# Loads at the joints reordered, scores and attention begun later in their stages, value products three logits behind, rotation in three banks

## The chip, the cores and the metric

The kernel runs on all 8 cores of one Trainium2 chip. Each core works on one sequence of the batch, and no core waits for another. The time is device microseconds (us) of the slowest core. A core has five engines that run their own instruction streams in order: TensorE (PE, matmuls), VectorE (DVE), ScalarE (ACT), GpSimd (POOL) and SyncE (SP, which here only issues DMAs). They meet at semaphores.

## What is computed

A decoder of two layers on x of 2048 rows by 1024 columns per core. Layer 0 is retention and an MLP, layer 1 is indexer-selected sparse attention and an MLP.

```python
# layer 0: 4 heads, key width 256, value width 512, chunks of 128
q, k = rope(q, pos), rope(k, pos) * DK ** -0.5
scores = (qb @ kb.T) * decay_mask
o = scores @ vb + (qb * q_decay) @ state
x = x + (rmsnorm(o) * silu(g)) @ w_out
# layer 1: 8 query heads on 2 key/value heads, 8 indexer heads of width 64
score = sum_h relu(qi_h @ ki.T) * wi_h          # per query over all earlier keys
idx = top_k(score, 256)
x = x + softmax(q @ k[idx].T) @ v[idx] @ w_out
# after each: x = x + square(relu(rmsnorm(x) @ w_up)) @ w_down, inner width 4096
```

The kernel keeps the 256 keys of a query by a threshold that 16 rounds of bisection find, and adds a large negative number to the logits of the others.

## The kernel before

The program is a list of units (`make_plan`), and every engine walks the same list and emits its part of each unit; so the list is the order of work on each engine, and an engine that waits holds up everything behind it in the list. `merge` interleaves lists by a cost per unit, each between two fractions of a stretch (0.0 to 1.0), and `deal` spreads MLP units over a list of stages by a number for how long each stage needs.

**Retention** (about the first 800 us) goes head by head in 16 steps of 512 rows. Per step there are 4 `qk` units (two 128-row halves of q, then two of k, 8 matmuls each, line 716), two `rope` units (VectorE lines 1073 to 1080, GpSimd 1346 and 1349), a `ktr` transpose of the keys (725), and for each of 4 chunks a `v` and a `g` projection (737), the scores `s` (746), the state `st` (754) and the output `o` (762, 767). In the first steps first norms with their transposes `n2` (704) lie between them. `assign_banks` gives every product one of the 8 PSUM banks (2 KB per partition) from a ring: `q` holds banks 4 and 5 for `qk`, `pb` holds 6 and 7 for `n2` and `ktr`, `c` holds 0 to 3 for the rest. TensorE waits until the bank's last user is through. GpSimd issues the weight loads of a head (four DMAs, line 1312, `wq`, `wk`, `wv`, `wg`), SyncE loads x, the positions and the constants.

**Output and MLP.** `op` (777) multiplies the gated outputs, which SyncE has transposed from DRAM (`oT`, line 1523), with the output weights. Each MLP pass takes half of the rows (8 tiles of 128) and 8 groups of 512 inner columns: 8 `up` units (789), then 16 `dn` units (800), which VectorE adds to `xacc` (line 1129). `wl` units on GpSimd load `mlp_w_up` (1402) and `mlp_w_down` (1399) into slots ahead of use, `xm` on SyncE loads the residual rows, `ht` (1555) the transposed normed rows. In the last group each tile is stored (`xs`), normed for layer 1 (`n1`, `ns`, stored as `hn_dsa`), and reloaded transposed by `dt` (1605).

**Layer 1** is done in two halves of 8 query tiles, D0 and D1, beside MLP passes. A half begins with `sparse_proj`: per tile `dt`, the projection `pj` (811, 40 matmuls), the combination `pr` on GpSimd (1430 to 1445), and stores and transposes of the result (`kl`, `qd`). `dwin` (1421) loads its weights in five DMAs, `dp1` reloads eight rotation tables for the second half. Then come 6 stages over pairs of tiles: X are the indexer scores `ix` (824), B the bisection and its mask (ACT 997, VectorE 1258, mask transposed by `mt`), C the attention of the pair before, per key tile a logit `L` (831, 834), its exponent on ScalarE (1009) in one of four buffers, a value product `P` and a denominator (843, 845) in banks 6 and 7, then `ev` and the output product `oo` (854).

## Time and profile before

| what | value |
|---|---|
| median of 3 runs | 2682.86 us (2680.34 to 2833.58) |
| the profiled execution | 2683.59 us, span of its slowest core (core 1) 2682.0 us |
| spans of the 8 cores | 2660.5 to 2682.0 us |
| TensorE busy | 2099.8 us, 78% of the span |
| VectorE, GpSimd, ScalarE busy | 1380.7 us (51%), 1037.8 us (39%), 951.1 us (35%) |
| chain that ended last, by engine | PE 55%, DVE 10%, issue 10%, DMA 10%, ACT 5%, POOL 5% |

TensorE is the engine to follow: it is busy nearly four fifths of the span, and what is left is a sum of many waits, each with a releaser in the trace. The span is nearly the whole time of the execution (1.6 us lie outside).

### The profile page before, as it was taken

Reading aid. Unit: us, or ns where it says so; the run is one execution under the profiler, and the core shown is the slowest. Engines: PE = TensorE matmul, PEld = TensorE weight load, DVE = VectorE, ACT = ScalarE, POOL = GpSimd, SP = SyncE. Lnnn points to the kernel's source line nnn. Section 1 sums busy time; section 2 is a strip of 40 time slices with the busy share of each in tenths; the row PEclk is TensorE's granted clock in tenths of the full one; section 3 lists DMA queues with packets and bytes.
Section 4 is the critical chain, followed back from the end, with each engine's and each line's share of the span. In section 5 each row is a group of like instructions: output and inputs, shape, how many; then the busy total and the mean of one; then the engine's idle time right before and its main releaser. Section 6 shows DMA issues by size and latency. Waiting matters only on the chain.

```text
span 2682.0 us, 38388 instructions; the slowest of 8 cores (2660.5 to 2682.0 us)
## 1 busy us (share of the span) xinstructions
PE 2099.8 (78%) x9136; PEld 867.5 (32%) x9136; DVE 1380.7 (51%) x2300; ACT 951.1 (35%) x1866; POOL 1037.8 (39%) x1155
## 2 busy tenths in 40 slices
PE   3668888889775997596987764867888796678999
PEld 1223333334332443242332321322223232233444
DVE  3544444434323574365777612658987886313334
ACT  2333333423210121252444631322355465752111
POOL 3224343423222342376454112577656462001332
PEclk8789999989888999797988986877989898899999
DMA  7503231354969656545334277442323022137653
GB/s 174 103 11 48 48 51 29 66 122 137 171 166 131 122 82 143 133 101 101 72 72 91 54 135 214 114 89 46 52 53 67 21 60 49 28 90 150 126 81 93
DMA packets 262622, 247.74 MB, mean 92 GB/s; under 512 B 146576, under 2 KB 212496, under 8 KB 262160
## 3 DMA queue, kind: packets, MB, share of 16 engines
q0 software_dynamic: 81376, 96.77, 24.4%
q1 hardware_dynamic: 181040, 148.52, 20.6%
q8 instruction: 93, 1.52, 0.2%
q14 instruction: 113, 0.93, 0.1%
HBM read 243.18 MB, written 65.54 MB: 115 GB/s over the span
## 4 chain that ended last, share of the span: by engine, by line
PE 55%; DVE 10%; issue 10%; DMA 10%; ACT 5%; POOL 5%; SPq 3%; DVEq 1%; ACTq 0%; POOLq 0%
PE ps L800 12%; PE ps L789 11%; PE ps L737 6%; PE ps L811 4%; PE ps L716 4%; PE ps L777 4%; PE ps L854 3%; DMA arena<-mlp_w_up 2%; PE ps L843 2%; PE ps L831 2%; DMA arena<-og_ret 2%; POOL arena L1470 2%; PE ps L845 2%; SPq L1555 2%; PE ps L824 2%
## 5 line engine op out<-in xcount | busy, mean ns | idle before, releaser
L800 PE MATMUL ps<-arena 128*128 128x512 bf16 x2048 | 512.2, 402 | 86.2 <-DVE arena L1129 38.5
L789 PE MATMUL ps<-arena 128*128 128x512 bf16 x2048 | 480.7, 390 | 57.1 <-DMA arena<-mlp_w_up 30.1
L1129 DVE TENSOR_TENSOR arena<-arena,ps 128x512 f32<-128x512 f32 x512 | 337.7, 682 | 231.6 <-PE ps L800 228.6
L1413 POOL TENSOR_TENSOR arena<-arena 128x512 bf16<-128x512 f32 x256 | 272.1, 1068 | 442.6 <-ACT arena L931 431.0
L1470 POOL TENSOR_TENSOR arena<-arena 128x512 f32<-128x512 f32 (+3 forms) x280 | 309.6, 1106 | 229.8 <-DVE arena L1212 213.6
L931 ACT ACTIVATE arena<-ps 128x512 f32<-128x512 f32 x256 | 151.5, 594 | 582.3 <-PE ps L789 540.4
L800 PEld LDWEIGHTS ps<-arena 128*128 128x128 bf16 x2048 | 199.3, 101 | 353.6 <-issue 154.0
L789 PEld LDWEIGHTS ps<-arena 128*128 128x128 bf16 x2048 | 198.7, 100 | 313.0 <-issue 97.5
L737 PE MATMUL ps<-arena 128*128 128x512 bf16 x1024 | 250.1, 394 | 23.9 <-ACT arena L896 17.9
L1009 ACT ACTIVATE arena<-ps 128x512 bf16<-128x512 f32 x272 | 157.3, 592 | 207.9 <-PE ps L834 205.0
L1212 DVE TENSOR_SCALAR arena<-ps,arena 128x512 f32<-128x512 f32 (+3 forms) x280 | 181.6, 665 | 62.0 <-PE ps L824 33.2
L1326 POOL TENSOR_SCALAR arena<-arena 128x1 f32<-128x1 f32 x64 | 15.3, 239 | 462.9 <-ACT arena L875 461.5
L1059 DVE SCALAR_TENSOR_TENSOR arena<-arena 128x1024 bf16<-128x1024 f32 x64 | 90.7, 1417 | 182.0 <-POOL arena L1329 171.3
L716 PE MATMUL ps<-arena 128*128 128x512 bf16 x512 | 138.0, 419 | 52.6 <-DVE arena L1075 43.6
L997 ACT ACTIVATE arena<-arena 128x512 bf16<-128x512 f32 (+6 forms) x112 | 151.7, 1354 | 64.3 <-DVE arena L1243 63.6
L875 ACT ACTIVATE arena<-arena 128x1024 bf16<-128x1024 f32 x64 | 67.5, 1056 | 274.5 <-DVE arena L1119 140.4
L843 PE MATMUL ps<-arena 128*128 128x512 bf16 x272 | 107.9, 397 | 65.4 <-ACT arena L1009 48.4
L1258 DVE TENSOR_SCALAR_CACHE_REDUCE arena<-arena 128x384 bf16<-128x384 f32 (+6 forms) x112 | 157.3, 1404 | 2.4 <-DVE arena L1265 0.5
L811 PE MATMUL ps<-arena 128*128 128x512 bf16 (+1 forms) x640 | 120.6, 349 | 43.5 <-DMA arena<-hn_dsa 43.5
L777 PE MATMUL ps<-arena 128*128 128x512 bf16 x512 | 123.3, 401 | 38.8 <-DMA arena<-og_ret 36.5
L824 PE MATMUL ps<-arena 64*128 64x512 bf16 (+3 forms) x320 | 98.4, 375 | 70.4 <-DMA arena<-qd 36.8
L1367 POOL TENSOR_TENSOR arena<-arena 128x512 f32<-128x512 f32 x64 | 82.1, 1282 | 184.4 <-ACT arena L903 184.3
(115 smaller groups left out, 2561.7 us busy)
## 6 DMA issues: line engine op xcount, KB each, us to landing
arena<-mlp_w_up POOLq DMA_DIRECT2D x32, 1024.0 KB, 10.7
arena<-mlp_w_down POOLq DMA_DIRECT2D x32, 1024.0 KB, 9.0
xs<-arena SPq DMA_DIRECT2D x48, 512.0 KB, 3.0
arena<-xs SPq DMA_DIRECT2D x48, 512.0 KB, 9.0
arena<-x SPq DMA_DIRECT2D x32, 512.0 KB, 6.2
arena<-ret_w_in POOLq DMA_DIRECT2D x8, 1024.0 KB, 29.5
og_ret<-arena SPq DMA_DIRECT2D x64, 128.0 KB, 2.1
hn_m<-arena SPq DMA_DIRECT2D x32, 256.0 KB, 2.3
```

The costliest lines, as they stand in the source:

```text
L716: ins = pe.matmul(out=ps[bk][:], lhsT=wt[:, k, dti * 128:(dti + 1) * 128], rhs=b["hT"][:, k, tb * 512:(tb + 1) * 512], start=(k == 0), sto ...
L737: ins = pe.matmul(out=ps[bk][:], lhsT=b["hT"][:, k, c * 128:(c + 1) * 128], rhs=b["w%s%d" % (kind, h % 2)][:, k, :], start=(k == 0), stop= ...
L777: ins = pe.matmul(out=ps[bk][:], lhsT=b["oT%d" % (t % 2)][:, j, :], rhs=w[:, half * 512:(half + 1) * 512], start=(j == 0), stop=(j == 15))
L789: ins = pe.matmul(out=ps[bk][:], lhsT=wup[:, kk, j * 128:(j + 1) * 128], rhs=hT[:, kk, tb * 512:(tb + 1) * 512], start=(kk == 0), stop=(kk ...
L800: ins = pe.matmul(out=ps[bk][:], lhsT=b["uT"][:, j, t * 128:(t + 1) * 128], rhs=wdn[:, j, half * 512:(half + 1) * 512], start=(j == 0), st ...
L811: ins = pe.matmul(out=ps[bk][:, 0:c1 - c0], lhsT=b["hd%d" % (t % 2)][:, k, :], rhs=b["win"][:, k, c0:c1], start=(k == 0), stop=(k == KT - 1))
L843: pe.matmul(out=ps[6][:], lhsT=b["vtm"][:, kt, g * ADH:(g + 1) * ADH], rhs=b["eb%d" % (li % 4)], start=(kt == 0), stop=(kt == qt))
L1009: act.activation(out=b["eb%d" % (n % 4)], in_=ps[X.bank[(kind, n)][0]][:], func=AF.Exp, scale=ADH ** -0.5).then_inc(sem["l_a"], 1)
L1129: dve.tensor_tensor(out=xs, in0=xs, in1=ps[X.bank[(kind, n)][0]][:], op=ALU.add).then_inc(sem["dn_d"], 1)
L1212: dve.tensor_scalar(out=b["ri%d" % (r % 3)][:, 0:w], in0=src, scalar1=0.0, scalar2=b["wall"][:, qt, hi:hi + 1], op0=ALU.max, op1=ALU.mult) ...
L1413: pool.tensor_tensor(out=b["uT"][:, j, tb * 512:(tb + 1) * 512], in0=r, in1=r, op=ALU.mult).then_inc(sem["up_p"], 1)
L1470: pool.tensor_tensor(out=sc, in0=sc, in1=b["ri%d" % (r % 3)][:, 0:w], op=ALU.add).then_inc(sem["ix_p"], 1)
```

## The change

- **Rotation in three banks.** The ring `q` gets bank 7 beside 4 and 5; `pb` keeps bank 6 alone.
- **Start.** Of head 0's weights `wq` and `wk` are issued first, `wv` and `wg` only after the second norm; head 1's follow after norms 11 and 15, not 7. The positions come in four loads, each in front of the table that needs it.
- **End of retention.** `oT 15` stands ahead of the eight `xm` loads, which are spread over the second part of the output tail.
- **First MLP half.** The five `dwin` loads are spread over 0.4 to 0.9 of the stretch instead of standing together at 0.05 to 0.12; those for the second half are spread over the last stage of D0.
- **Between the halves.** `dp1` comes right after D0, ahead of `ht`. `dt` of the first two tiles stands inside the MLP's last group, two `ht` more behind it, and the MLP's units ahead of the first `pj` are six, not nine.
- **Stages.** The score-only stage counts 12 more of need, so `deal` gives it more MLP (18.5 in place of 4.3 us of its cost table in D0, 34.0 in place of 23.5 in D1), taken from the others. Its start at 0.45 has no other list beside it, only `qi` loads. Attention begins at 0.12 of a stage, not 0.07.
- **Value products** follow their logit by three (`LAG`), not two.

```diff
@@ attend_units
-    for i in range(len(seq) + 2):
+    for i in range(len(seq) + LAG):
         if i < len(seq):
             out.append(("L", qt) + seq[i])
-        if i >= 2:
-            out.append(("P", qt) + seq[i - 2])
-            if seq[i - 2][1] == nk - 1:
-                out.append(("ev", qt, seq[i - 2][0]))
+        if i >= LAG:
+            out.append(("P", qt) + seq[i - LAG])
+            if seq[i - LAG][1] == nk - 1:
+                out.append(("ev", qt, seq[i - LAG][0]))
@@ sparse_stages
-        streams = [(u, lo, 1.0) for u, lo in ((X, 0.0), (B, 0.0), (C, 0.07)) if u]
+        streams = [(u, lo, 1.0) for u, lo in ((X, 0.0 if m >= 0 else 0.45), (B, 0.0), (C, 0.12)) if u]
+        if m < 0:
+            need += 12.0
@@ make_plan
-    P.extend(merge((loads + tail, 0.0, 0.9), (m0a[:10], 0.0, 1.0)))
-    rest = m0a[10:]
-    P.extend(merge((rest, 0.0, 1.0), ([("dpos",), ("dwin", 0)], 0.05, 0.12),
+    first, m0a = m0a[:10], m0a[10:]
+    P.extend(merge((tail, 0.0, 0.9), (loads, 0.3, 1.0), (first, 0.0, 1.0)))
+    P.extend(merge((m0a, 0.0, 1.0), ([("dpos",)], 0.08, 0.1), ([("dwin", 0, i) for i in range(5)], 0.4, 0.9),
                    ([("dtab", i) for i in range(8)], 0.15, 0.95)))
...
-    P.extend([("ht", 1, 0, i) for i in range(HT)])
-    P.extend(m0b_t)
-    P.extend([("xm", 1, 0, t) for t in range(HT)] + [("dp1",)])
+    P.add("dp1")
+    P.extend([("ht", 1, 0, i) for i in range(4)])
+    early = []
+    for u in m0b_t:
+        early.append(u)
+        if u[0] == "ns" and u[2] in (HT + 1, HT + 2):
+            early.append(("dt", u[2] - 1))
+        if u[0] == "ns" and u[2] in (HT + 4, HT + 5, HT + 6, HT + 7):
+            early.append(("ht", 1, 0, u[2] - HT))
+    P.extend(early)
+    P.extend([("xm", 1, 0, t) for t in range(HT)])
...
-    P.extend(m1a[:9])
-    P.extend(deal(m1a[9:], D1))
+    P.extend(m1a[:6])
+    P.extend(deal(m1a[6:], D1))
@@ assign_banks
-    rings = {"all": list(range(8)), "pb": [6, 7], "q": [4, 5], "c": [0, 1, 2, 3], "six": list(range(6))}
+    rings = {"all": list(range(8)), "pb": [6], "q": [4, 5, 7], "c": [0, 1, 2, 3], "six": list(range(6))}
@@ pool_program
-            if n == 7:
-                load_ret(1)
+            if n == 1:
+                load_ret(0, 1)
+            elif n in (11, 15):
+                load_ret(1, n // 4 - 2)
```

**The rotation's banks, TensorE, a step of retention.** The rows name the bank (ps) and the semaphores waited for. `L716` (727 after the change) is a half of the projection; with `wk1` it is of the keys. The two query halves before these rows are in ps4 and ps5 in both. Before:

```order
L762 MATMUL ps0<-arena,sT2 128x512 [waits st_d,s_d,v_a]
L767 MATMUL ps0<-arena 128x512 [waits sb_a]
L767 MATMUL ps0<-arena 128x512
L737 MATMUL ps1<-arena 128x512 [waits s_d,wv1]
L737 MATMUL ps1<-arena 128x512 x7
L716 MATMUL ps4<-arena 128x512 [waits rope_d,wk1]
L716 MATMUL ps4<-arena 128x512 x7
L737 MATMUL ps2<-arena 128x512 [waits st_d,wg1]
```

After:

```order
L773 MATMUL ps0<-arena,sT2 128x512 [waits st_d,s_d,v_a]
L778 MATMUL ps0<-arena 128x512 [waits sb_a]
L778 MATMUL ps0<-arena 128x512
L748 MATMUL ps1<-arena 128x512 [waits s_d,wv1]
L748 MATMUL ps1<-arena 128x512 x7
L727 MATMUL ps7<-arena 128x512 [waits rope_d,wk1]
L727 MATMUL ps7<-arena 128x512 x7
L748 MATMUL ps2<-arena 128x512 [waits st_d,wg1]
```

The order is the same. The first key half no longer takes the bank of the first query half, whose rotation stands just ahead of it, but one that an older rotation freed.

**SyncE where retention ends.** `DMA_TRANSPOSE arena<-og_ret` is `oT`, `arena<-xs` is `xm`, `xs<-arena` and `hn_m<-arena` are the stores of a finished tile. Before:

```order
L1523 DMA_TRANSPOSE arena<-og_ret 128x16x128
L1483 DMA xs<-arena 128x1024
L1483 DMA hn_m<-arena 128x1024
L1483 DMA arena<-x 128x1024
L1483 DMA arena<-xs 128x1024 x8
L1523 DMA_TRANSPOSE arena<-og_ret 128x16x128
L1483 DMA xs<-arena 128x1024
L1483 DMA hn_m<-arena 128x1024
```

After:

```order
L1494 DMA arena<-x 128x1024
L1540 DMA_TRANSPOSE arena<-og_ret 128x16x128
L1494 DMA arena<-xs 128x1024 x2
L1494 DMA xs<-arena 128x1024
L1494 DMA hn_m<-arena 128x1024
L1494 DMA arena<-xs 128x1024 x5
L1494 DMA xs<-arena 128x1024
L1494 DMA hn_m<-arena 128x1024
L1494 DMA arena<-xs 128x1024
```

The last transpose no longer stands behind the eight loads; the stores of the last two tiles now stand among them.

**SyncE between the halves of layer 1.** `tb_` are the tables of `dp1`, `arena<-hn_m` is `ht`, `arena<-hn_dsa` is `dt`. Before, the end of the MLP's last group and what follows (the eight `ht` stand ahead of the group):

```order
L1483 DMA xs<-arena 128x1024
L1483 DMA hn_dsa<-arena 128x1024
L1483 DMA arena<-xs 128x1024 x8
L1483 DMA arena<-tb_Tqs 128x1024
L1483 DMA arena<-tb_Tqc 128x1024
L1483 DMA arena<-tb_Tks 128x1024
L1483 DMA arena<-tb_Tkc 128x1024
L1483 DMA arena<-tb_Tis 128x512
L1483 DMA arena<-tb_Tic 128x512
L1483 DMA arena<-tb_Tjs 128x512
L1483 DMA arena<-tb_Tjc 128x512
L1605 DMA_TRANSPOSE arena<-hn_dsa 128x8x128 x4
```

After, from the last two tables on, with the first three of the group's eight tiles:

```order
L1494 DMA arena<-tb_Tjs 128x512
L1494 DMA arena<-tb_Tjc 128x512
L1572 DMA_TRANSPOSE arena<-hn_m 128x8x128 x4
L1494 DMA xs<-arena 128x1024
L1494 DMA hn_dsa<-arena 128x1024
L1494 DMA xs<-arena 128x1024
L1494 DMA hn_dsa<-arena 128x1024
L1622 DMA_TRANSPOSE arena<-hn_dsa 128x8x128
L1494 DMA xs<-arena 128x1024
L1494 DMA hn_dsa<-arena 128x1024
L1622 DMA_TRANSPOSE arena<-hn_dsa 128x8x128
```

The tables and four `ht` now come before the group, and the first two `dt` are issued while its tiles are still being finished; the eight `xm` come after it.

## Rows read from the trace of the kernel before

**Rows 1.** Busy time by stretch, core 1: each engine, then granted clock, DMA share, GB/s

```profile
core 1: us, PE busy (x) PEld busy (x) DVE busy (x) ACT busy (x) POOL busy (x), PEclk, DMA share, GB/s
...
201.00:530.00 329.00, 280.51 (x1321) 123.53 (x1320) 134.39 (x234) 130.84 (x250) 137.75 (x171) 0.97 0.27 45
...
1205.00:1605.00 400.00, 310.51 (x1260) 118.96 (x1260) 235.05 (x470) 175.55 (x373) 159.13 (x175) 0.88 0.46 86
...
1779.00:2440.00 661.00, 518.36 (x2024) 186.00 (x2024) 440.76 (x691) 320.92 (x560) 301.65 (x289) 0.89 0.27 54
```

**Rows 2.** Waits over the whole span: who waited for whom, total, times, longest

```profile
PE ps L843 <- ACT arena L1009: 48.4, 17, 14.1
...
PE ps L716 <- DVE arena L1075: 43.6, 15, 6.2
PE ps L811 <- DMA arena<-hn_dsa: 43.5, 2, 36.8
...
PE ps L831 <- DMA arena<-arena: 37.3, 5, 15.1
```

**Rows 3.** TensorE: waits from 67 to 201 us; timeline (start, duration, what, [idle before, releaser])

```profile
PE ps L716 <- DVE arena L1075: 15.3, 3, 6.2
...
294.97 3.21 PE L716 MATMUL ps<-arena 128*128 128x512 bf16 x8 [2.71 <-DVE arena L1075]
297.98 2.29 PE L737 MATMUL ps<-arena 128*128 128x512 bf16 x8
300.11 0.27 PE L746 MATMUL ps<-arena 128*128 128x128 bf16 x2
```

**Rows 4.** Timeline, ScalarE, the copies behind two transposes in retention

```profile
111.59 1.92 ACT L880 COPY arena<-ps 128x1024 bf16<-128x1024 bf16 x2
```

**Rows 5.** Timeline, TensorE, the start: its two waits for retention weights

```profile
37.41 6.25 PE L716 MATMUL ps<-arena 128*128 128x512 bf16 x16 [7.22 <-DMA arena<-ret_w_in]
...
49.40 3.40 PE L737 MATMUL ps<-arena 128*128 128x512 bf16 x8 [4.01 <-DMA arena<-ret_w_in]
```

**Rows 6.** Timeline, TensorE, from retention's end on; last, a row of the chain of waits

```profile
778.99 5.81 PE L777 MATMUL ps<-arena 128*128 128x512 bf16 x16 [11.23 <-DMA arena<-og_ret]
...
824.42 15.65 PE L789 MATMUL ps<-arena 128*128 128x512 bf16 x64 [15.44 <-DMA arena<-mlp_w_up]
...
874.89 16.01 PE L789 MATMUL ps<-arena 128*128 128x512 bf16 x64 [14.69 <-DMA arena<-mlp_w_up]
...
904.71 13.81 PE ps L789 x64
```

**Rows 7.** Timeline, SyncE's queue, the same stretch: eight residual loads, the transpose behind them

```profile
757.75 5.60 SPq L1483 DMA_DIRECT2D arena<-xs  x8
763.55 13.13 SPq L1523 DMA_TRANSPOSE arena<-og_ret  x1
```

**Rows 8.** Chain of waits, then the page's DMA issues (KB each, median us to landing): mlp_w_up

```profile
837.41 37.34 DMA arena<-mlp_w_up
...
arena<-mlp_w_up POOLq DMA_DIRECT2D x32, 1024.0 KB, 10.7
```

**Rows 9.** Timeline, TensorE then SyncE's queue, between the two halves of layer 1

```profile
1687.88 9.06 PE L811 MATMUL ps<-arena 128*128 128x512 bf16 x40 [36.78 <-DMA arena<-hn_dsa]
...
1605.06 11.66 SPq L1555 DMA_TRANSPOSE arena<-hn_m  x8
...
1650.45 0.33 SPq L1483 DMA_DIRECT2D hn_dsa<-arena  x1
...
1660.22 7.45 SPq L1483 DMA_DIRECT2D arena<-tb_Tjs  x1
...
1670.90 27.38 SPq L1605 DMA_TRANSPOSE arena<-hn_dsa  x3
```

**Rows 10.** Timeline, SyncE's queue: the first and the last of eight qd stores of half 1

```profile
1709.71 0.34 SPq L1483 DMA_DIRECT2D qd<-arena  x1
...
1773.13 0.34 SPq L1483 DMA_DIRECT2D qd<-arena  x1
```

More of the change, by code:

```diff
@@ L47 @@
 ACT_HEADS = ()
+LAG = 3
 class Plan:
@@ L288, in score_units, with sparse_proj @@
     return [("ix", qt, kb, hi) for kb in range(nkb) for hi in range(IH)]
-def sparse_proj(H):
+def sparse_proj(H, first):
     t0 = H * HT
-    out = [("dt", t0), ("dt", t0 + 1)]
+    out = [("dt", t0), ("dt", t0 + 1)] if first else []
     for t in range(t0, t0 + HT):
@@ L1415, in pool_program @@
         elif kind == "dwin":
[L1416 to L1423 removed]
+            wait_all(pool, X, "sel0" if key[0] else "ret")
+            c0, c1 = CB[key[1]]
+            pool.dma_start(out=b["win"][:, :, c0:c1],
+                           in_=I["dsa_w_in"][0][:, c0:c1].rearrange("(k p) f -> p k f", p=128)
+                           ).then_inc(sem["w_in"], 16)
         elif kind == "pr":
```

36 lines of the change are left out of this document (17 added, 19 removed).

## Prediction

> **What bounds the kernel now.** I read the busy times by stretch first. TensorE leads in every stretch, 280.5 of 329 us in the steady part of retention, 310.5 of 400 in the first half of layer 1, 518.4 of 661 in the second, and no other engine is near its own limit over a whole stretch [rows 1]. So the time is TensorE's work plus its idle time. The totals of waits say who ends that idle time: rotation in VectorE (43.6 us, 15 times), transposed rows for the sparse projection (43.5 us, one wait of 36.8), exponents (48.4 us, 17 times), masks (37.3 us, 5 times) [rows 2]. Then the timelines of these places, since a wait is worth its length only where what released it can come sooner.
>
> The clock belongs to the price. Where nothing waits, 64 matmuls of 512 columns take 13.81 us [rows 6], 8 of them 1.73. After a wait of 2.71 us the next two such groups take 3.01 and 2.13 us from start to start (294.97, 297.98, 300.11) [rows 3]: 5.14 less 3.45, or 1.7 us more, and the stretch has a granted clock of 0.97, between the levels of 1.2 and 2.4 GHz [rows 1]. The wait and its half-speed tail leave together.
>
> **The change, part by part.** The sum is made against the profiled execution, 2683.6 us (span 2682.0), 0.7 us over the median of the three runs.
>
> *Rotation in three banks.* The key projection now takes bank 7, freed a rotation ago, so TensorE runs on for 1.73 us while VectorE rotates, and when the next half wants bank 4 or 5 the rotation is over. All 15 waits should go. The early ones (three between 67 and 201 us, 15.3 us together [rows 3]) lie among first norms that ScalarE and VectorE do in series, so of them I take 10. The other twelve are 43.6 - 15.3 = 28.3 us, plus 1.7 us of slow clock, which I take for nine of them, since some will be too short for it, 15.3: 43.6. Cost on the other side: `n2` has one bank. Where two stood back to back, the second now waits for the copy of the first, half of 1.92 us [rows 4] and what ScalarE has ahead of it; 3 us in all. Net -50; bounds -25 (half of the waits return as waits on scores, states or gates) and -58.
>
> *Start.* TensorE waits 7.22 us for `wk` and 4.01 us for `wg` [rows 5], with four loads in flight from the first microsecond. The first wait should go, the second can shrink only as far as the loads' sum does, which loses 0.75 MB of positions out of some 9.5 MB written. Between 0 and -11.2; I take -5, since `wv` and `wg` start later and their wait takes back part of `wk`'s. Head 1's loads move into an idle time of the queues and are needed only at the next head: 0.
>
> *End of retention.* The last transpose was held 13.13 us behind eight loads [rows 7], and TensorE waited 11.23 us for it; its next 16 matmuls took 5.81 us instead of 13.81 / 4 = 3.45 [rows 6]. In front of the loads it goes out at once. That is -13.6, less 1.6 for what is left of its landing: -12 (0 to -13.6). The `xm` tiles come 10 us later, but the first `dn` needs only the first of them. The wait of 15.44 us for the second `mlp_w_up` [rows 6] stays: that load may start only when retention's last store has landed, and moves with it.
>
> *`dwin` spread.* Its five loads stood in GpSimd's queue just ahead of the third `mlp_w_up`, which therefore took 37.34 us to land against a median of 10.7 [rows 8], and TensorE stood 14.69 us, then ran 16.01 us where 13.81 is usual [rows 6]. Without them it lands in time: -16.9. Later each `dwin` piece stands in front of one weight load; at (37.34 - 10.7) / 5, about 5 us each; TensorE waited for no weights in the groups that follow, so their lead hides most of it. I take +3 (all of it in front of four loads would be 21): -14 (+4 to -17).
>
> *Between the halves.* TensorE stood 36.78 us until 1687.88 [rows 9]. The two `dt` were issued last, at 1670.90, behind the eight `xm` and eight tables, whose queue was so full that one table took 7.45 us to issue [rows 9]. Now they are issued with the norms of the third and fourth tile and are there when the MLP group ends. What is late next is the last `ht`: six `up` stand ahead of `pj 8`, two of them need it, and it is issued after the last norm's store, at 1650.45 before [rows 9]. But the tables now stand ahead of the group. Before, `ht` held SyncE 11.66 us from 1605.06 [rows 9]; eight loads of 4 MB held a transpose 13.13 us [rows 7], so 3 MB hold the first `ht` some 10 us, and three more take 4.4. The group's first store comes about 5 us later, and its pace per tile (add, square, root, scale in turn) is no faster. So the last norm's store at 1656, `ht` landed at 1661, two `up` at half speed (6.9 us), `pj 8` at about 1668: 20 us earlier, of which the two `up` left for later cost little, since TensorE is idle anyway until the scores. From `pj 8` on the length of the projection is GpSimd's: eight `qd` stores in steps of (1773.13 - 1709.71) / 7 = 9.06 us [rows 10] against 7.17 us of TensorE. So the 20 us carry through to the first score. -20 (0 to -28).
>
> The Trainium skill (DMA: Bandwidth & Descriptors, section on queues, rings and completion order) says that each DMA engine consumes the descriptors of one queue in ring order. Taken alone it speaks against this edit: each store behind the tables waits for all their 3 MB, and by the held transpose of rows 7 the group would start 10 us later, not 5, and the edit give 15 us. The row of 7.45 us shows the backing up; no row shows it behind tables alone.
>
> *Stages.* The mask waits are 37.3 us in 5; the longest, 15.1 us [rows 2], is in D0's last stage, where nothing else is left to run, and stays. For the others the later start of C gives some slack: -5 with what a third logit hides of exponents (0 to -20; the longest exponent wait, 14.1 us [rows 2], comes from ScalarE being held by the bisection, which neither edit touches). The score-only stage gets 14.2 and 10.5 us more MLP. That only moves TensorE's work: in D0 the first `ix` stands at the head of its stage as before, because 0.45 has nothing to stand against, so its wait for `qd` stays. 0, from -8 to +12.
>
> Sum: -50 - 5 - 12 - 14 - 20 - 5 + 0 = -106. 2683.6 - 106 = 2577.6, so **2578 us**, 3.9% less.
>
> **Rivals.**
> 1. *The rotation's waits move.* VectorE, ScalarE and GpSimd form a ring of waits with TensorE in retention; if what is behind `qk` is as late as the rotation, only 15 of the 50 us come: 2578 + 35 = 2613. For it: the products of states and outputs wait for the same three engines. Against: VectorE is busy 134 of 329 us there [rows 1].
> 2. *Joints limited by bytes.* The same megabytes move through the same queues; transposes, `xm` and weights still collide, one place further on, and start, tail, `dwin` and half joint give 15 together instead of 51: 2614. For it: the 15.44 us wait that stays. Against: the queues' share is 0.27 in the neighbouring stretch [rows 1].
> 3. *Both*, and then no difference by 2%: 2578 + 35 + 36 = 2649. It needs that waits on data come back elsewhere at two thirds of their size.
> 4. *Slower: the third logit collides with the four exponent buffers.* ScalarE writes exponent n only after product n-4. If that product now stands late, each of 272 logits waits for one more exponent. Its price is up to 0.6 us each, 163 us: 2741. It decides from 106 / 272 = 0.39 us per logit on. Against: product n-4 stands ahead of logit n in TensorE's order before and after, so it is done when ScalarE can start.
>
> **How the numbers follow.** The forecast's case 0.60, 2545 to 2605; rival 1 0.13; rival 2 0.10; rival 3 0.13; rival 4 or another order in the stages that costs more than all else gives 0.04. Measurement of this kernel tells about 2% (54 us) from no change. Faster by over 2% is under 2629: the forecast, rivals 1 and 2, 0.83. Within 2%: rival 3, 0.13. Slower by over 2%: 0.04. If every term gave its far bound, 58 + 11 + 14 + 17 + 28 + 20 + 8 = 156, the time would be 2528. The range leaves out that corner and rivals 3 and 4: 2538 to 2632.
>
> **What would show it.** Right: no wait of `qk` on the rotation over 1 us and a granted clock near 1.00 in steady retention; one weight wait of some 15 us, not two, after retention; no `og_ret` wait for tile 15; `pj 8` some 20 us after the last `dn` of its group at most, and the eight projections still 9.06 us apart. Wrong: state or gate waits in place of the rotation's; `mlp_w_up` landing in over 20 us at each `dwin`; the first `xs` of the joint group over 15 us behind its `dn`; D0 or D1 longer than now from their first score on; exponent waits over 50 us in total.

## The result and the profile after

The changed kernel takes 2587.57 us (median of 3 runs, 2586.99 to 2827.02), the kernel before 2682.86: a ratio of 0.9648 with a 95% interval of 0.9607 to 0.969, so 95 us less. Some executions fall into a slower state of the chip, which all ratios here leave out and medians of runs do not. The profiled execution has a span of 2585.4 us on core 2, with spans of 2562.4 to 2585.4 over the cores. The forecast was 2578 and its range 2538 to 2632. Line numbers below are 11 or more higher than before: L716 (`qk`) is L727, L789 (`up`) L800, L800 (`dn`) L811, L811 (`pj`) L822, L824 (`ix`) L835, L831 (logits) L842, L843 (value products) L854, L1129 (`xacc`) L1140, L1483 L1494, L1555 (`ht`) L1572. The experiments' kernels shift them by a few more.

The view of busy time by stretch, the same 279 us of steady retention before and after, columns as in [rows 1]:

```profile
201.00:480.00 279.00, 237.34 (x1110) 104.03 (x1109) 114.81 (x200) 109.34 (x209) 117.83 (x145) 0.96 0.26 43
```

```profile
201.00:480.00 279.00, 255.21 (x1255) 115.71 (x1256) 126.10 (x220) 122.40 (x233) 130.71 (x164) 1.00 0.29 51
```

The granted clock is 1.00 where it was 0.96, and 1255 matmuls fit where 1110 did, with TensorE busy for 255 of 279 us. Next the waits over the whole span, which answer [rows 2] (who waited for whom, total, times, longest):

```profile
PE ps L811 <- DVE arena L1140: 50.4, 14, 11.5
PE ps L835 <- DMA arena<-qd: 41.0, 2, 23.6
PE ps L842 <- DMA arena<-arena: 33.3, 4, 14.3
PE ps L811 <- DMA arena<-mlp_w_down: 32.6, 4, 23.1
PE ps L854 <- ACT arena L1020: 30.9, 15, 15.4
...
PE ps L800 <- DMA arena<-hn_m: 24.8, 2, 16.9
```

The rotation's wait has left the list. Exponents stand at 30.9 us, masks at 33.3 in 4. The 36.8 us wait for `hn_dsa` is gone too; 16.9 us for an `hn_m` load and 11.5 for VectorE took its place. The places themselves, on TensorE's timeline:

```profile
41.77 5.28 PE L727 MATMUL ps<-arena 128*128 128x512 bf16 x16 [11.57 <-DMA arena<-ret_w_in]
...
52.22 3.44 PE L748 MATMUL ps<-arena 128*128 128x512 bf16 x8 [3.18 <-DMA arena<-ret_w_in]
...
759.46 16.88 PE L800 MATMUL ps<-arena 128*128 128x512 bf16 x64 [16.57 <-DMA arena<-mlp_w_up]
...
1024.22 1.87 PE L811 MATMUL ps<-arena 128*128 128x512 bf16 x4 [23.11 <-DMA arena<-mlp_w_down]
1036.46 4.00 PE L822 MATMUL ps<-arena 128*128 128x512 bf16 x9 [10.38 <-DMA arena<-hn_dsa]
...
1548.53 3.57 PE L811 MATMUL ps<-arena 128*128 128x512 bf16 x8 [11.47 <-DVE arena L1140]
...
1579.35 6.18 PE L800 MATMUL ps<-arena 128*128 128x512 bf16 x16 [16.91 <-DMA arena<-hn_m]
...
1676.63 0.81 PE L835 MATMUL ps<-arena 64*128 64x512 bf16 x2 [23.65 <-DMA arena<-qd]
```

The first two rows answer [rows 5] and are later, not earlier. There is one long wait for `mlp_w_up` and not two, and none for tile 15's `og_ret` [rows 6]. `pj 8` now begins 6 us after the row at 1579.35, at 1585.4, instead of 1687.88 [rows 9]. SyncE's queue between the halves:

```profile
1528.46 11.35 SPq L1572 DMA_TRANSPOSE arena<-hn_m  x4
1539.91 0.53 SPq L1494 DMA_DIRECT2D xs<-arena  x1
...
1573.94 1.55 SPq L1572 DMA_TRANSPOSE arena<-hn_m  x1
...
1605.81 0.34 SPq L1494 DMA_DIRECT2D qd<-arena  x1
...
1669.22 0.34 SPq L1494 DMA_DIRECT2D qd<-arena  x1
```

The first four `ht` held the queue 11.35 us behind the tables, so the group's first store left at 1539.91. The last `ht` was issued at 1573.94. The eight `qd` stores are (1669.22 - 1605.81) / 7 = 9.06 us apart, as before [rows 10].

One core's landmarks differ from another's by some us, so the account is made over all eight. For each core I took the start of five TensorE products from its timeline, each where its wait ends, and the end of the span: the first output product (wait for `og_ret`), the first `w_up` product after it (wait of over 8 us), the `down` product that waits for `w_down` at the first joint, and the first scores of both halves (waits for `qd`, called score 0 and score 1). The table has the median over eight cores of the time from each to the next, and of the whole span.

```
                             to op   to w_up  to w_down  to score 0  to score 1  to end    span
before                       543.4    277.1     268.8      120.8       561.4     897.9   2672.4
changed                      497.2    261.8     261.8      119.7       528.9     901.0   2571.4
changed, banks as before     547.1    267.6     258.2      119.8       530.0     906.1   2628.5
before, three banks          496.8    269.3     267.8      121.5       562.3     898.7   2619.9
changed, dwin in one block   499.4    260.4     274.3      120.2       527.5     903.9   2584.6
changed, old half joint      497.9    263.9     259.6      119.6       556.4     896.4   2594.6
changed, old tail            496.0    268.0     255.8      120.3       529.3     904.5   2573.3
changed, old stages          496.7    260.0     257.8      121.4       537.6     897.4   2575.2
changed, two logits          496.4    261.5     258.9      120.3       529.4     906.8   2575.9
changed, weights at once     496.2    261.4     259.2      120.4       530.9     906.0   2575.5
changed, positions at once   495.4    260.8     255.5      119.8       529.0     904.5   2566.8
new order, second joint      496.5    263.4     260.2      120.6       527.8     901.3   2569.8
new order, both joints       493.1    258.9          354.1             531.3     906.3   2546.9
new order, first joint       495.1    260.2          350.8             534.3     906.7   2547.8
```

Columns where an edit touches nothing show the spread of such a median: 255.5 to 261.8, 119.6 to 121.4, 901.0 to 906.1. So in the column to `w_down` and in the last one a difference of under 6 us is nothing, in the others one of under 4. The last three rows reorder the joints further; where `w_down` is no longer waited for, two columns are one. From before to changed the columns give 46.2 + 15.3 + 7.0 + 1.1 + 32.5 - 3.1 = 99 us, and the spans 101. What counts as moved work can be counted too: from score 1 to the end TensorE loads weights 3079 or 3080 times on each core before, 3107 or 3108 times in the changed kernel, 3087 or 3088 with the old half joint and 3099 or 3100 with the old stages. So 28 matmuls more stand behind score 1, 20 by the joint and 8 by the stages; at the 13.81 us that 64 of them take at full clock [rows 6] that is 6 us.

### The profile page after: what moved, and what is told of

It is laid out like the page before. It is cut to its first block, busy times and chain, and to the rows that moved or that the text cites. A ratio compares the mean times of both kernels' runs of the same rounds, so it can differ in the third digit from the quotient of the medians.

```text
span 2585.4 us, 38486 instructions; the slowest of 8 cores (2562.4 to 2585.4 us)
## 1 busy us (share of the span) xinstructions
PE 2066.1 (80%) x9136; PEld 860.9 (33%) x9136; DVE 1373.6 (53%) x2300; ACT 949.2 (37%) x1866; POOL 1037.6 (40%) x1155
## 4 chain that ended last, share of the span: by engine, by line
PE 54%; DVE 12%; issue 10%; DMA 9%; ACT 6%; POOL 4%; SPq 3%; DVEq 1%; ACTq 0%; POOLq 0%
PE ps L800 13%; PE ps L811 11%; PE ps L748 7%; PE ps L788 4%; PE ps L727 4%; PE ps L822 3%; PE ps L865 2%; PE ps L854 2%; DMA arena<-mlp_w_up 2%; PE ps L842 2%; SPq L1572 2%; PE ps L856 2%; PE ps L845 2%; DVE arena L1140 2%; ACT arena L1008 2%
## 5 line engine op out<-in xcount | busy, mean ns | idle before, releaser
L811 PE MATMUL ps<-arena 128*128 128x512 bf16 x2048 | 502.6, 395 | 106.1 <-DVE arena L1140 50.4
L800 PE MATMUL ps<-arena 128*128 128x512 bf16 x2048 | 479.9, 390 | 60.6 <-DMA arena<-hn_m 24.8
L1140 DVE TENSOR_TENSOR arena<-arena,ps 128x512 f32<-128x512 f32 x512 | 337.7, 682 | 247.3 <-PE ps L811 238.2
L1481 POOL TENSOR_TENSOR arena<-arena 128x512 f32<-128x512 f32 (+3 forms) x280 | 310.1, 1108 | 247.1 <-DVE arena L1223 227.4
L811 PEld LDWEIGHTS ps<-arena 128*128 128x128 bf16 x2048 | 196.2, 100 | 365.3 <-issue 162.8
L800 PEld LDWEIGHTS ps<-arena 128*128 128x128 bf16 x2048 | 199.0, 100 | 315.7 <-issue 99.7
L748 PE MATMUL ps<-arena 128*128 128x512 bf16 x1024 | 246.0, 390 | 24.4 <-ACT arena L907 16.1
L1223 DVE TENSOR_SCALAR arena<-ps,arena 128x512 f32<-128x512 f32 (+3 forms) x280 | 181.4, 664 | 48.7 <-PE ps L835 26.2
L835 PE MATMUL ps<-arena 64*128 64x512 bf16 (+3 forms) x320 | 101.8, 372 | 75.9 <-DMA arena<-qd 41.0
L748 PEld LDWEIGHTS ps<-arena 128*128 128x128 bf16 x1024 | 101.0, 100 | 153.1 <-issue 42.2
L842 PE MATMUL ps<-arena 128*128 128x512 bf16 x272 | 112.1, 412 | 49.6 <-DMA arena<-arena 33.3
L854 PE MATMUL ps<-arena 128*128 128x512 bf16 x272 | 107.0, 393 | 50.2 <-ACT arena L1020 30.9
L788 PE MATMUL ps<-arena 128*128 128x512 bf16 x512 | 121.1, 396 | 25.8 <-DMA arena<-og_ret 24.8
```

Source lines behind the costliest of these rows:

```text
L748: ins = pe.matmul(out=ps[bk][:], lhsT=b["hT"][:, k, c * 128:(c + 1) * 128], rhs=b["w%s%d" % (kind, h % 2)][:, k, :], start=(k == 0), stop= ...
L788: ins = pe.matmul(out=ps[bk][:], lhsT=b["oT%d" % (t % 2)][:, j, :], rhs=w[:, half * 512:(half + 1) * 512], start=(j == 0), stop=(j == 15))
L800: ins = pe.matmul(out=ps[bk][:], lhsT=wup[:, kk, j * 128:(j + 1) * 128], rhs=hT[:, kk, tb * 512:(tb + 1) * 512], start=(kk == 0), stop=(kk ...
L811: ins = pe.matmul(out=ps[bk][:], lhsT=b["uT"][:, j, t * 128:(t + 1) * 128], rhs=wdn[:, j, half * 512:(half + 1) * 512], start=(j == 0), st ...
L842: pe.matmul(out=ps[bk][:], lhsT=b["kT"][:, g, kt * 128:(kt + 1) * 128], rhs=b["qTr%d" % (qt % 3)][:, 4 * g:4 * g + 4, :].rearrange("p h q ...
L854: pe.matmul(out=ps[6][:], lhsT=b["vtm"][:, kt, g * ADH:(g + 1) * ADH], rhs=b["eb%d" % (li % 4)], start=(kt == 0), stop=(kt == qt))
```

## Experiments

### Rotation: two runs

The changed kernel with the banks as before:

```diff
-    rings = {"all": list(range(8)), "pb": [6], "q": [4, 5, 7], "c": [0, 1, 2, 3], "six": list(range(6))}
+    rings = {"all": list(range(8)), "pb": [6, 7], "q": [4, 5], "c": [0, 1, 2, 3], "six": list(range(6))}
```

> The changed kernel with the rotation's banks as before (ring q with banks 4 and 5, ring pb with 6 and 7), all else as changed. Theory: the waits of the projection on the rotation come back, some 15 with 40 to 45 us together, and the granted clock of steady retention falls to about 0.97; time 2588 + 50 = 2638 us (2628 to 2645). Rival, the waits had only moved to the states and scores: 2588 + 15 = 2603 us, and the new waits on states and scores in the changed kernel shrink here by what the rotation's grow.

And the kernel before with this line alone the other way round:

> The kernel before with the rotation's three banks alone. Theory, the term stands by itself: 2683 - 50 = 2633 us (2627 to 2640), with no wait of the projection on the rotation over 1 us. Rival, it pays only together with the new loads of the start (head 1's weights out of the way of x): 2683 - 25 = 2658 us.

Measured: 2646.47 us, ratio 0.9816 (0.9777 to 0.9855), and 2637.22 us, ratio 0.9786 (0.9754 to 0.9818). The three banks alone bring (1 - 0.9786) x 2694 = 58 us; taken from the changed kernel they cost (0.9816 - 0.9648) x 2694 = 45. By column: 49.9 or 46.6 us up to the first output product and 5.8 or 7.8 us behind it, where the last heads of retention lie. Waits over the whole span and clock of the changed kernel with two banks, and one product of its timeline:

```profile
PE ps L727 <- DVE arena L1086: 43.8, 15, 6.3
PE ps L765 <- DVE arena L1110: 11.8, 12, 3.1
...
201.00:480.00 279.00, 237.24 (x1108) 104.09 (x1106) 114.58 (x199) 108.70 (x208) 118.06 (x145) 0.96 0.26 43
...
185.12 4.96 PE L748 MATMUL ps<-arena 128*128 128x512 bf16 x16 [8.94 <-ACT arena L907]
```

In the changed kernel that product, and the waits of the states (L765) and of a gate projection (L748) for the scores' copies:

```profile
PE ps L765 <- DVE arena L1110: 11.8, 12, 3.1
PE ps L748 <- DVE sT L1100: 3.8, 2, 2.0
...
175.26 5.09 PE L748 MATMUL ps<-arena 128*128 128x512 bf16 x16 [7.97 <-ACT arena L907]
```

So the rotation's waits and the clock of 0.96 come back together, in the same 279 us that hold 1108 instead of 1255 matmuls. The waits of the states are the same with two and three banks, 11.8 us; of the 43.8 us only the 3.8 of row L748 turn up on the scores' copies, which settles the rival of the first expectation; that of the second, half the gain without the new start, falls with the 58 us. By the product at 175.26 us 185.12 - 175.26 = 9.9 us are won, net of what is new there. A wait for ScalarE's copies after transposes is new with three banks, too. It is in both kernels that have them (the first line is the kernel before with three banks, the second the changed one), and in the two-bank kernels no `n2` waits for them. That is the price of the one bank of `n2`, and all three waits stand before 160 us:

```profile
PE ps L704 <- ACT arena L880: 5.1, 3, 1.9
```

```profile
PE ps L715 <- ACT arena L891: 5.1, 3, 1.9
```

### `dwin`

```diff
-    P.extend(merge((m0a, 0.0, 1.0), ([("dpos",)], 0.08, 0.1), ([("dwin", 0, i) for i in range(5)], 0.4, 0.9),
+    P.extend(merge((m0a, 0.0, 1.0), ([("dpos",)], 0.08, 0.1), ([("dwin", 0, i) for i in range(5)], 0.09, 0.0901),
```

> The changed kernel with the five dwin loads of the first half together again in front of the third mlp_w_up. Theory, queue order: the second weight wait (some 15 us) comes back, and the small waits that the spread loads cost later (some 4 us) go: 2588 + 10 = 2598 us. Rival, bytes: the spread loads cost later what they give here, 2588 us within 3.

Measured: 2610.06 us, ratio 0.9686 (0.9644 to 0.9729), which does not separate it from 0.9648. The column to `w_down` does: 274.3 against 255.5 to 261.8 in the nine other runs that have the changed kernel's `dwin` and first joint. GpSimd's queue and then TensorE, in the run:

```profile
772.77 0.94 POOL L1432 DMA_DIRECT2D arena<-dsa_w_in  x1 [0.31 <-issue]
...
778.50 0.87 POOL L1432 DMA_DIRECT2D arena<-dsa_w_in  x1 [0.59 <-issue]
779.39 0.87 POOL L1416 DMA_DIRECT2D arena<-mlp_w_up  x1
...
814.84 5.52 PE L800 MATMUL ps<-arena 128*128 128x512 bf16 x16 [11.49 <-DMA arena<-mlp_w_up]
```

The third `w_up` is issued right behind the five loads and TensorE waits 11.49 us for it. The block does not stand exactly where the kernel before had it, which may be why this column is 6 us longer here than there (268.8). The edit is therefore worth between 268.8 - 258.9 = 10 us and 274.3 - 258.9 = 15 us, where 258.9 is the median of those nine, and the first theory holds. What the spread pieces cost is a new, short wait for weights, which six of the eight cores of the changed kernel have some 120 us behind their first `w_up` product (median of all eight 2.7 us) and which is gone in this run. On the changed kernel's timeline:

```profile
882.28 16.91 PE L800 MATMUL ps<-arena 128*128 128x512 bf16 x64 [2.92 <-DMA arena<-mlp_w_up]
```

With 16.91 us for 64 matmuls instead of 13.81 that is about 6 us on this core.

### Between the halves

The loads, the tables and the order of the second joint as before, with the tables behind the `xm`, `dt` as part of the projections and nine MLP units ahead of them instead of six:

```diff
-    P.add("dp1")
-    P.extend([("ht", 1, 0, i) for i in range(4)])
...
+    P.extend([("ht", 1, 0, i) for i in range(HT)])
+    P.extend(m0b_t)
+    P.extend([("xm", 1, 0, t) for t in range(HT)] + [("dp1",)])
-    D1 = [(sparse_proj(1, False), 75.0)] + [(u, nd) for u, nd in sparse_stages(1)]
+    D1 = [(sparse_proj(1, True), 75.0)] + [(u, nd) for u, nd in sparse_stages(1)]
...
-    P.extend(m1a[:6])
-    P.extend(deal(m1a[6:], D1))
+    P.extend(m1a[:9])
+    P.extend(deal(m1a[9:], D1))
```

> The changed kernel with the joint between the halves of layer 1 as before: eight ht ahead of the MLP group, xm and tables ahead of dt, nine MLP units ahead of the first projection. Theory: a wait of some 37 us in front of the first projection of half 1 comes back, that of 17 us on the last ht and the 11 us in the group shrink: 2588 + 22 = 2610 us (2605 to 2615). Rival, the tables in front of the group's stores give back most of it: 2588 + 5 = 2593 us.

Measured: 2614.18 us, ratio 0.9692 (0.9652 to 0.9732). The wait is back, on TensorE's timeline:

```profile
1619.77 1.86 PE L814 MATMUL ps<-arena 128*128 128x512 bf16 x4 [29.53 <-DMA arena<-hn_dsa]
```

The column to score 1 is 27.5 us longer, but the one behind it is 5 to 10 us shorter. The view by stretch, from the second half's first score to the last joint, changed kernel and this run:

```profile
core 2: us, PE busy (x) PEld busy (x) DVE busy (x) ACT busy (x) POOL busy (x), PEclk, DMA share, GB/s
1676.63:2365.15 688.52, 536.18 (x2117) 194.29 (x2117) 451.13 (x709) 321.89 (x564) 307.74 (x293) 0.89 0.30 57
```

```profile
1712.84:2392.16 679.32, 524.87 (x2056) 192.36 (x2098) 446.23 (x704) 322.10 (x564) 307.90 (x293) 0.89 0.30 58
```

Some matmul records are missing from the second row, so the weight loads (second pair) are compared: the changed kernel has 19 more of them there, 20 up to the end, and the stretch is 9.2 us longer. The MLP units that no longer stand ahead of the projections are done later, where TensorE is the bound. What the joint gives in the end is 27.5 us less 5 to 10, some 20; the whole, (0.9692 - 0.9648) x 2694 = 12 us, has an interval wider than the difference.

### Retention's tail

```diff
-    P.extend(merge((tail, 0.0, 0.9), (loads, 0.3, 1.0), (first, 0.0, 1.0)))
+    P.extend(merge((loads + tail, 0.0, 0.9), (first, 0.0, 1.0)))
```

> The changed kernel with one edit: at the end of the retention half the eight loads of x for the MLP stand ahead of the tail's og_ret loads on SyncE's queue again. Over the eight cores the stretch from the first output product to the first w_up product has a median of 277.1 us before, 267.6 with everything changed but the banks, 269.3 with the three banks alone and 261.8 in the changed kernel. Theory Q (the tail's transposed loads wait behind these eight loads): one wait for og_ret of 10 to 13 us is back after 700 us, and the stretch is 7 to 12 us longer, 269 to 274 us. Theory B (the wait went because the third bank shifted the tail's products): the stretch stays at 262 us and the time of the whole at 0.965 of the one before.

Measured: 2603.64 us, ratio 0.9682 (0.9654 to 0.9709). The wait is back, and the next one, for `w_up`, is shorter than the 16.57 us of the changed kernel:

```profile
728.43 5.72 PE L788 MATMUL ps<-arena 128*128 128x512 bf16 x16 [9.29 <-DMA arena<-og_ret]
...
770.89 4.34 PE L800 MATMUL ps<-arena 128*128 128x512 bf16 x13 [12.56 <-DMA arena<-mlp_w_up]
```

The column to `w_up` is 268.0 instead of 261.8: 6 us, a little under what theory Q expected. Over the eight cores the wait for `og_ret` has a median of 8.5 us, and the wait for `w_up` one of 13.1, against 16.9 in the changed kernel: of the 8.5 us and some 2 of slow products, 4 return in the next wait.

### Stages and the third logit: two runs

```diff
-        streams = [(u, lo, 1.0) for u, lo in ((X, 0.0 if m >= 0 else 0.45), (B, 0.0), (C, 0.12)) if u]
-        if m < 0:
-            need += 12.0
+        streams = [(u, lo, 1.0) for u, lo in ((X, 0.0), (B, 0.0), (C, 0.07)) if u]
```

> The changed kernel with one edit: in the stages of both sparse halves the scores start with their stage again, attention starts at 0.07 of its stage and the first stage's need is without the 12 us. The span from the first score to the last stage's mask wait of the first half took 376.6 us before and 367.6 us after. Theory S, the stage numbers bring these 9 us: it goes back to 374 to 377 us and the whole is 5 to 12 us longer. Theory L, the third logit in flight brings them: it stays at 368 us and the time of the whole is within 3 us of the changed kernel's (about 0.965 of the one before).

```diff
-LAG = 3
+LAG = 2
```

> The changed kernel with one edit: value products run two logits behind again. Waits of logits and value products for ScalarE's exp (15.4 us at the longest, 30.9 us in 15 times in the changed kernel, 48.4 us in 17 before) are what it is about. Theory L, the third logit brings the 9 us of the first half and the 17.5 us of that row: the row is back at 45 to 50 us, and the whole is 8 to 18 us longer. Theory S, the stage numbers bring them: the row stays near 31 us and the whole within 3 us of the changed kernel's (0.965 of the one before).

Measured: 2589.41 us, ratio 0.9636 (0.9599 to 0.9673), and 2590.66 us, ratio 0.9649 (0.9614 to 0.9684); the changed kernel's is 0.9648. The old stages cost 8.7 us up to score 1 and give 4 to 9 back behind it. The new ones move 8 matmuls from one stretch to the other, 1.7 us at full clock; what the rest of the exchange is stays open. This edit and the old half joint don't add up: with both old, the last column is 897.9 and 898.7, not 10 to 19 us shorter. With two logits the row of exponent waits is what it was, as theory L said, yet the second half takes the same time, as theory S said; waits, then the same stretch:

```profile
PE ps L854 <- ACT arena L1020: 48.7, 16, 16.2
...
1675.54:2364.13 688.59, 530.12 (x2117) 192.84 (x2117) 451.25 (x709) 323.24 (x564) 307.63 (x293) 0.90 0.30 57
```

688.59 us against 688.52 with three, on one core each; over eight cores the last column differs by 906.8 - 901.0 = 5.8 us, within its spread. TensorE's busy time is 6 us higher with the third logit, for the same 2117 matmuls, at a clock of 0.89 instead of 0.90. So the logits no longer stand waiting, but the stretch ends no sooner; what paces it in their place no run isolates. On the 9 us of the first half theory S holds and theory L doesn't: they come from the stage numbers. S's own forecast for the whole, 5 to 12 us longer with the old stages, is not seen, since they are given back.

### The start: two runs

```diff
     load_ret(0, 0)
+    load_ret(0, 1)
...
-            if n == 1:
-                load_ret(0, 1)
-            elif n in (11, 15):
+            if n in (11, 15):
```

> The changed kernel with one edit: all four weights of head 0 are issued by POOL at once, as before, and the positions stay in four parts. Over the eight cores the first product with the last weight (wg) stands at 49.3 to 51.5 us with the old start (16 cores of two kernels) and at 51.4 to 56.4 us with the new one (32 cores of four kernels). Theory W, the late issue of wv and wg (POOL reaches it at 15.4 us, behind its waits for ScalarE) is what lost the 3 us: the medians come back to 50 us here, or below, since the positions still stand out of the way. Theory P, the four parts of the positions lost it: 53 us stays. Either way the time of the whole moves by 3 us or less, which the rounds can hardly tell, so the traces of the eight cores decide.

```diff
-            load_positions(0)
             dma(b["inv"], K["inv128"], "c_inv")
+            for tb in range(4):
+                load_positions(tb)
...
-            if t % 4 == 0:
-                load_positions(t // 4)
```

> The changed kernel with one edit: the four parts of the positions are all issued at the start, 1 MB together, as before; wv and wg of head 0 stay late. Theory P (the parts of the positions dealt between the x tiles lost the 3 us): the first product with wg comes back from 53 to about 50 us on the eight cores. Theory W (the late issue of the weights lost it): it stays at 53 us or goes to 55, because 0.75 MB more stand ahead of the weights, about 3 us at the 250 GB/s of the first 10 us.

In the second run the four parts are issued back to back at the start (the kernel before had one load of all positions). Measured: 2594.11 us, ratio 0.9645 (0.9602 to 0.9689), and 2630.53 us, ratio 0.9626 (0.958 to 0.9673). Medians over eight cores of the first product with `wk` and the first with `wg`: 37.5 and 49.7 us before, 41.1 and 52.9 changed, 39.8 and 52.3 with the weights at once, 34.4 and 50.9 with the positions at once. (The 250 GB/s that the second expectation gives for the first 10 us are about the changed kernel's rate from 20 to 30 us, 244; its first 10 us have 157.) One core of the run with the positions at once:

```profile
34.94 4.89 PE L727 MATMUL ps<-arena 128*128 128x512 bf16 x16 [5.50 <-DMA arena<-ret_w_in]
45.44 3.57 PE L748 MATMUL ps<-arena 128*128 128x512 bf16 x8 [5.61 <-DMA arena<-ret_w_in]
50.68 3.57 PE L748 MATMUL ps<-arena 128*128 128x512 bf16 x8 [1.66 <-DMA arena<-ret_w_in]
```

So dealing the parts of the positions between the other loads cost 2 us of the 3 (theory P). The late weights cost 0.6, less than the cores differ, and they did not relieve `wk`, which is no later with all four weights at once (39.8 us). With the positions back to back `wk` is the earliest of the four, and the late issue of `wv` then shows as 5.61 us. The DMA view, all queues, from 10 to 20 us, changed kernel and this one:

```profile
DMA packets 1698, 2.04 MB, mean 204 GB/s; under 512 B 395, under 2 KB 1247, under 8 KB 1698
```

```profile
DMA packets 1679, 2.28 MB, mean 228 GB/s; under 512 B 233, under 2 KB 1063, under 8 KB 1679
```

The queues moved 2.28 MB instead of 2.04 in these 10 us. Why the parts move faster back to back than between other loads, no run settles.

### A new order at the joints: three runs

At the second joint, tables and `ht` are dealt behind the stores of the tiles:

```diff
+    ht1 = [("ht", 1, 0, i) for i in range(HT)]
+    tb1 = [("dp1", i) for i in range(8)]
+    behind = {0: tb1[:1] + ht1[:1], 1: [("dt", HT)] + ht1[1:2] + tb1[1:2], 2: [("dt", HT + 1)] + ht1[2:3] + tb1[2:3],
+              3: ht1[3:5] + tb1[3:4], 4: ht1[5:6] + tb1[4:6], 5: ht1[6:7] + tb1[6:8], 6: ht1[7:8]}
...
+        if u[0] == "ns":
+            early += behind.get(u[2] - HT, [])
```

> A new order between the halves: the eight tables and the eight hn loads, which the changed kernel puts in one group ahead of the joint's tiles, are dealt one or two per tile behind each tile's store. In the changed kernel the first group of the joint waits 11.5 us (its store could not go out before 1539.9 us behind that group on SyncE's queue), the last hn load keeps TensorE 16.9 us and pj 8 begins at 1585.5. Theory Q, a queue's place is what these waits are: both go or shrink below 5 us, the stretch from the first half's first score to the second's falls from 528.9 us to 507 to 515, and the whole to about 0.958 of the one before (2570 of 2683). Theory P, the joint is paced by what comes behind it (9.06 us a tile on VectorE for qd): the stretch falls by less than 6 us, and the wait for qd of 23.7 us grows by what the others lose.

Measured: 2586.38 us, ratio 0.9614 (0.959 to 0.9638), with 527.8 us in the column to score 1 where the changed kernel has 528.9. TensorE, then SyncE's queue:

```profile
1559.02 8.48 PE L800 MATMUL ps<-arena 128*128 128x512 bf16 x32 [14.23 <-DMA arena<-hn_m]
1576.50 6.51 PE L800 MATMUL ps<-arena 128*128 128x512 bf16 x16 [9.00 <-DMA arena<-hn_m]
...
1675.52 0.81 PE L835 MATMUL ps<-arena 64*128 64x512 bf16 x2 [23.29 <-DMA arena<-qd]
...
1551.38 6.22 SPq L1572 DMA_TRANSPOSE arena<-hn_m  x2
```

The waits of 11.47 and 16.91 us became 14.23 and 9.00: the first store no longer waits, the first `ht` does, and two transposes take 6.22 us to issue. The DMA issues of the joint, changed kernel and this one (count, median us from issue to landing):

```profile
arena<-hn_m SPq DMA_TRANSPOSE x8, 4.2
```

```profile
arena<-hn_m SPq DMA_TRANSPOSE x8, 6.1
```

The same loads land in 6.1 us instead of 4.2. Theory P holds for the time, but the wait did not go into `qd`, as it expected: it went back into the loads of the same joint, as rival 2 said of all joints. The expectation gives the pace of 9.06 us per tile to VectorE, the prediction to GpSimd; no run tells which of them sets it.

At the first joint as well, where TensorE waits for `w_down` (23.11 us) and then for `hn_dsa` (10.38 us):

```diff
+    ht0 = [("ht", 0, 1, i) for i in range(HT)]
+    behind0 = {0: ht0[:1], 1: ht0[1:2] + [("dt", 0)], 2: ht0[2:3] + [("dt", 1)], 3: ht0[3:4], 4: ht0[4:6],
+               5: ht0[6:8]}
...
-    D0 = [(sparse_proj(0, True), 75.0)] + [(u, nd) for u, nd in sparse_stages(0)]
+    S0 = sparse_proj(0, False)
+    D0 = [(S0[8:], 60.0)] + [(u, nd) for u, nd in sparse_stages(0)]
...
+    P.extend(S0[:8])
```

> The same, and at the first joint too: the eight hn loads and the first two tables are dealt behind the stores of that joint's tiles, and the first two projections stand ahead of the first down product. There the changed kernel waits 23.1 us for w_down and 10.4 for hn_dsa, and takes 119.7 us from the end of that wait to the first score. Theory Q: the projections lie beside the w_down transfer, these two waits sum to under 15 us instead of 33, and the whole is 15 to 25 us shorter than with the second joint alone, 0.949 to 0.953 of the one before. Theory T, the transfer of w_down and the projections' loads share the same bytes: the wait moves ahead of the projections, and the gain at this joint is under 6 us.

> The changed kernel with the new order at the first joint alone (hn loads and the first two tables dealt behind the stores, two projections ahead of the first down product), the second joint as the changed kernel has it, and the positions in one block at the start. Medians over the eight cores: from the first w_up product to the first score 381.5 us in the changed kernel and 354.1 with both joints reordered; from there to the second half's first score 528.9 and 531.3; first output product 497.2 in the changed kernel and 495.4 with the positions in one block. Theory J, the first joint's order is all that the reordered kernel gained and the second joint's is worth nothing: 354 us stays, the next stretch is 528 to 532, and the whole is at 0.953 to 0.957 of the one before. Theory K, the second joint's order does its part: the stretch behind it is 535 us or more, or the whole is above 0.960.

Measured: 2564.35 us, ratio 0.9568 (0.951 to 0.9626), and, with the second joint left as it was and the positions back to back, 2560.05 us, ratio 0.9554 (0.9532 to 0.9577). The latter's TensorE at the first joint, and the stretch from 940 to 1110 us in the changed kernel and in it:

```profile
977.46 5.28 PE L807 MATMUL ps<-arena 128*128 128x512 bf16 x12 [8.17 <-DMA arena<-hn_m]
...
1017.79 8.83 PE L829 MATMUL ps<-arena 128*128 128x512 bf16 x39 [7.25 <-DMA arena<-hn_dsa]
...
1110.23 0.26 PE L842 MATMUL ps<-arena 64*128 64x128 bf16 x1 [17.55 <-DMA arena<-qd]
```

```profile
940.00:1110.00 170.00, 119.93 (x569) 52.87 (x568) 69.60 (x120) 50.14 (x125) 70.42 (x83) 0.87 0.56 125
```

```profile
940.00:1110.00 170.00, 129.50 (x615) 58.16 (x626) 82.70 (x147) 65.37 (x174) 93.20 (x109) 0.90 0.69 147
```

Waits of 23.11 and 10.38 us became 8.17 and 7.25: two projections now run while `w_down` is on its way. With both joints reordered the ratio stays a little above what theory Q expected of it, since the second joint gave nothing. From the first `w_up` product to score 0 it takes 350.8 us instead of 261.8 + 119.7 = 381.5, 30.7 us less, of which the next column takes 5.4 back (534.3, a little more than theory J allowed). Theory J holds for the whole and for the place of the gain. This version is (0.9648 - 0.9554) x 2683 = 25 us below the changed kernel, and not to be told from the one with both joints (median spans 2547.8 and 2546.9).

## Why the prediction held, and where it did not

The time lies in the range, and the mechanism of the largest term is shown. That the whole is only 10 us off is in part luck: terms missed by up to 8 us, in both directions.

**Rotation**, forecast -50 (bounds -25 and -58): 54 to 56 by columns, 58 and 45 by the two ratios. The mechanism is shown: waits gone, clock at 1.00. The 3 us for the one bank of `n2` are 5.1 us of waits. Net of them, and with only two of the three early waits passed, 9.9 us are won by 175 us, where the sum had 10 - 3 = 7 for all three. That leaves 44 to 46 us for the third early wait (2.9 us) and the late ones, for which the sum had 43.6. So the term that was too small is the early one, of whose 15.3 us I took 10.

**Start**, forecast -5: wrong in sign, +3 at the first product with `wg`. The failed step is "the first wait should go": it grew from 7.22 to 11.57 us. The positions in parts, which I had counted as a relief, cost 2 us of the 3, and the late `wv` and `wg` did not relieve `wk`.

**End of retention**, forecast -12: 6 to 9.5 (268.0 less 261.8; 277.1 less 267.6). The wait of 11 us is gone as described. The step that missed is that the wait for the second `mlp_w_up` "stays", and "moves with it": the median of it is 16.9 us with the new tail and 13.1 with the old, so 4 us of the gain went into it.

**`dwin`**, forecast -14 net: 10 to 15. The second weight wait is gone. The cost of the pieces, +3, is the wait at 882.28 us: a median of 2.7 us, with 3 us of slower products behind it.

**Between the halves**, forecast -20: some 20. The mechanism is right in each stage (first store 1539.91 behind held transposes, `ht` late, 9.06 us per tile after), with score 1 earlier by 27.5 us. The step that failed is that the `up` left for later "cost little, since TensorE is idle anyway until the scores": 20 matmuls stand behind score 1 by this edit, and 5 to 10 us came back there. The two errors, joint too small and cost of the moved work missing, nearly cancel. The sign that `pj 8` would stand "some 20 us after the last `dn`" missed as well: the median over eight cores is 32 us, 57 before, and the forecast's own times (last `dn` at 1634 + 5, `pj 8` at 1668) give 29. The group starts 5 us later, as taken: TensorE's wait in it is 11.47 us where, in the kernel before, it was 6.40:

```profile
1625.48 3.57 PE L800 MATMUL ps<-arena 128*128 128x512 bf16 x8 [6.40 <-DVE arena L1129]
```

The Trainium skill says (DMA: Bandwidth & Descriptors, section on queues, rings and completion order) that a DMA engine consumes one queue in ring order. Taken alone, that rule would have had the group 10 us later and the edit at 15 us, by the prediction's estimate; the trace shows 5. The four transposes do hold the first store for 11.35 us behind the tables, but the old order's eight held it for 11.66 us too [rows 9], so only the tables' share is new.

**Stages**, forecast -5: 0. The failed step is "-5 with what a third logit hides of exponents". It hides 17.8 us of that row, 48.7 to 30.9, and gives nothing that the columns show. **Share of the MLP**, forecast 0: right in sum, 8.7 us out of one stretch and 4 to 9 into the next, though the 8 matmuls that moved past score 1 don't make up all of it.

The half joint and the stages were measured one at a time; together they are 561.4 - 528.9 = 32.5 us less some 6 in the last column, 27, of which 7 belong to neither edit alone. So the sum by measured values is -55 + 3 - 7 - 12 - 27 = -98, against 99 by columns, 95 by the medians of the runs and 106 forecast. What the forecast had too much is start (8), tail (5) and `dwin` (2), less 5 for rotation and 2 for joint and stages.

**Rivals.** The rotation's waits did not move but for 3.8 us on the scores' copies (rival 1). Rival 2 is false of the change, whose start, tail, `dwin` and half joint gave about 36 us and not 15, but true of the one further reordering of the second joint that was run. Rival 3 needs both. Rival 4: exponent waits fell, to 30.9 us in total. One sign of being wrong did show: from score 1 on the second half is 3 to 8 us longer than before, with its 28 more matmuls.

## What to carry to other kernels

A ring of buffers one deeper was worth its waits plus the slow clock behind them here, and could be priced from one row of waits. Work moved out of an idle stretch is not free: ask whether TensorE is the bound where it lands, and charge at least its full length there (20 matmuls are 4.3 us, and 5 to 10 came back). A list of waits is no list of gains: a wait on the path of one engine's own chain (here exponents) can shrink by a third for nothing, and a wait on a full queue changes its name when the queue is reordered; independent compute put beside the transfer, as at the first joint, cut two waits of 33.5 us together to 15.4.

## What the runs showed of the hardware

Two things I had not expected. Four parts of one load moved less when dealt between other loads than when issued back to back: 204 against 228 GB/s over all queues from 10 to 20 us, on one core each, and `wk` usable at 41.1 or 34.4 us (medians over eight cores). And a transposed load was issued in 1.55 us between single stores (the row at 1573.94) and in 1.46 us each in the old joint (11.66 us for 8), but in 2.8 us each behind the tables (11.35 us for 4), and in 3.1 us each where tables and stores were mixed with them (6.22 for 2; single ones there took 1.2 to 3.6). So the time that the issuing engine is held is part of the price of a full queue.
